# Rows of the gate product read from PSUM, one-hots made on two engines, and an earlier opening

### What is the reference?

```python
def block(xb):                                    # 128 tokens
    qh = (xb @ w_query).reshape(tb, 8, 2, 128)
    scores = einsum('thpc,hpnc->thpn', qh, keys)  # 8 heads, 2 halves, 128 keys
    val, idx = top_k(scores, 16)
    cand = val[:, :, 0, :, None] + val[:, :, 1, None, :]      # 16 x 16
    top_s, pos = top_k(cand, 16)
    ids = take_along_axis(cand_id, pos)           # 128 experts a token
    gate = softmax(top_s)
    act = gelu(einsum('ted,td->te', u_emb[ids], xb))
    return einsum('te,ted->td', gate * act, v_emb[ids])
```

### What does the change do?

Five edits.

1. **Rows in PSUM.** ACT copies `xn` of tiles 0, 1 and 2 into two PSUM banks each (`seat`), and from slot 6 of these tiles the dot reads its second operand from there. Tile 0's row lies in the banks of the build, those of tiles 1 and 2 one after the other in `ex_lone`. DVE waits for `seated` at these slots. Tile 3's dots read SBUF as before.
2. **One-hots.** In tile 1's build ACT makes one of the two one-hots of even batches and both of odd ones, as relu(1 - 2 (j - i)^2); DVE makes the other one of even batches: 16 instead of 64 of line 2919. Tile 2's build is as before.
3. **Opening.** The keys, the third chunk of query weights and the gain are loaded during the norm, the query weights have three rooms, and PE does the queries of chunks 0 and 1 and then their scores, before chunk 2.
4. **`choose`.** The one-hots of both halves in one instruction of 1024 elements, and the sums too; the two products without a wait between them.
5. **Window attention.** The negated sink stands as a 257th column beside negated logits; a minimum over all gives the shift, and ACT's exponential with scale -1 sums the sink's term with the rest. Lines 1750, 1755, 1756, 1774 and 1707 are gone; POOL puts the column in (`seat`), one small copy for each unit.

```diff
-    def loads(self, sp, keys):
-        sp.dma_start(self.keys, keys).then_inc(self.keys_loaded, 16)
-        for n in range(2, self.STEPS):
-            sp.wait_ge(self.product, 2 * n - 2)
-            self.ring.order(sp, self.w, n % PH, n % 2)
+    def loads(self, sp):
+        for n in range(3, self.STEPS):
+            sp.wait_ge(self.product, 2 * n - 4)
+            sp.dma_start(self.w.shaped(self.rooms[n % 3]), self.w.source(n % PH)).then_inc(self.chunk_loaded[n % 3], 16)
...
+        then(nc.vector.tensor_tensor(e4, self.hf[:, :, :].unsqueeze(3).to_broadcast([P, 2, n * TOPK, 16]),
+                                     self.core.c[:, C_ROW:C_ROW + 16].unsqueeze(1).unsqueeze(2).to_broadcast([P, 2, n * TOPK, 16]), ALU.is_equal))
         for k in range(2):
...
+            last = nc.vector.tensor_tensor(e, e, pair(self.fi[:, :, :], k).unsqueeze(2).to_broadcast([P, n, 16, 16]), ALU.mult)
+        then(last)
+        then(nc.vector.tensor_reduce(self.chosen(tile)[:, :, mine], e4, AX.X, ALU.add))
...
+SEATED_AT = 6
+SCALAR_KINDS, VECTOR_KINDS = ((0,), (0, 1)), ((1,), ())
...
+        seated_in = {FIRST: build, 1: lone, 2: lone}
...
-                u = u_row(tile, s)
-                nc.vector.tensor_tensor_reduce(u, u, xn[:, tile, :], 1.0, 0.0, ALU.mult, ALU.add, dot[:, tile % 2, s:s + 1]).then_inc(dotted, 1)
+                u, row = u_row(tile, s), xn[:, tile, :]
+                if tile in seated_in and s >= SEATED_AT:
+                    dve.wait_ge(seated, 2 * (tile + 1))
+                    row = seated_in[tile][:, :]
+                nc.vector.tensor_tensor_reduce(u, u, row, 1.0, 0.0, ALU.mult, ALU.add, dot[:, tile % 2, s:s + 1]).then_inc(dotted, 1)
...
+            def make_hots(m):
+                if m == 0:
+                    act.wait_ge(negated, 1)
+                if m >= HOTS:
+                    act.wait_ge(built, first_built(0) + m - HOTS + 2)
+                kinds = SCALAR_KINDS[m % 2]
+                for kind in kinds:
+                    for t in range(BATCH):
+                        at = BATCH * m + t
+                        last = nc.scalar.activation(hot(m, kind)[:, t, :], row_of, ACT.Square, bias=less[:, kind, at:at + 1])
+                then(last)
+                both = hot_rooms[m % HOTS][:, 0:len(kinds), :]
+                then(nc.scalar.activation(both, both, ACT.Relu, scale=-2.0, bias=1.0))
...
+            def seat(tile):
+                for half in range(2):
+                    nc.scalar.activation(seated_in[tile][:, half * 512:(half + 1) * 512], xn[:, tile, half * 512:(half + 1) * 512], ACT.Copy).then_inc(seated, 1)
...
             act.wait_ge(closed, 1)
             keep_acc(FIRST)
+            act.wait_ge(copied, 1)
+            seat(1)
             gelu_tile(1)
+            seat(2)
             keep_turned(0)
             for m in range(BATCHES):
+                make_hots(m)
                 scale_hots(0, m)
...
-            for n in range(PH):
+            for n in range(Query.FIRST):
                 query.queries(pe, n)
-                if n:
+            for n in range(Query.FIRST):
+                query.dots(pe, n)
+            for n in range(Query.FIRST, PH):
+                query.queries(pe, n)
+                if n > Query.FIRST:
                     query.dots(pe, n - 1)
```

More of the change, by code:

```diff
@@ L2553, with __init__ @@
     STEPS = 2 * PH
-    def __init__(self, nc, core, ctx, h, scores, keys, q):
+    FIRST = 2
+    def __init__(self, nc, core, ctx, h, scores, keys, keys_loaded, third, third_loaded, q):
         self.nc, self.ring, self.w, self.h, self.scores = nc, core.ring, core.ring.take(), h, scores
         self.base = self.ring.filled
-        self.keys_loaded, self.product, self.copied, self.scored, self.kept = (
-            nc.alloc_semaphore(f"qu_{n}") for n in ("keys_loaded", "product", "copied", "scored", "kept"))
+        self.keys_loaded = keys_loaded
+        self.rooms = [*self.ring.raw, third]
+        self.chunk_loaded = [*self.ring.loaded, third_loaded]
+        self.product, self.copied, self.scored, self.kept = (
+            nc.alloc_semaphore(f"qu_{n}") for n in ("product", "copied", "scored", "kept"))
         self.keys, self.q = keys, q
@@ L2768, in chores_after, with experts_rooms, stage_experts_loads, _ @@
     return [chore for n, chore in enumerate(chores) if (n + 1) * SLOTS // len(chores) - 1 == s]
-def stage_experts(nc, core, dense, xn, h, gain, keys, ids, gate, chosen, dot, u_emb, v_emb, out):
+def experts_rooms(dense):
+    return (dense[:, 15104:15104 + D], dense[:, 4096:6144].rearrange("p (n k) -> p n k", n=2 * PH))
+def stage_experts_loads(nc, core, dense, gain, keys, gain_loaded, keys_loaded, third, third_loaded):
+    gain_room, keys_room = experts_rooms(dense)
+    with core.stage() as ctx:
+        block = core.open_block(ctx)
+        @block.sync
+        def _(sp):
+            sp.dma_start(keys_room, keys).then_inc(keys_loaded, 16)
+            w = core.ring.plan[-1]
+            sp.dma_start(w.shaped(third), w.source(2)).then_inc(third_loaded, 16)
+            sp.dma_start(gain_room, gain.partition_broadcast(P)).then_inc(gain_loaded, 16)
+def stage_experts(nc, core, dense, xn, h, gain_loaded, keys_loaded, hots, third_loaded, ids, gate, chosen, dot, u_emb, v_emb, out):
     sem = lambda n: nc.alloc_semaphore(f"ex_{n}")
@@ L2807, in stage_experts @@
         staging = {FIRST: x(0), 1: raw_part(0), 2: raw_part(1), LAST: x(3)}
-        acc = {FIRST: banks(nc, ctx, "ex_lone", 2), 1: query.qp, 2: query.sp}
-        build_ps = banks(nc, ctx, "ex_build", 2)
+        lone = ctx.enter_context(nc.psum_tensor("ex_lone", [P, D], F32))
+        build = ctx.enter_context(nc.psum_tensor("ex_build", [P, D], F32))
+        halves = lambda pair: [pair[:, half * 512:(half + 1) * 512] for half in range(2)]
+        acc = {FIRST: halves(lone), 1: query.qp, 2: query.sp}
+        build_ps = halves(build)
+        seated_in = {FIRST: build, 1: lone, 2: lone}
         block = core.open_block(ctx)
@@ L2821, in _ @@
         def _(sp):
-            sp.dma_start(gb, gain.partition_broadcast(P)).then_inc(gloaded, 16)
-            query.loads(sp, keys)
+            query.loads(sp)
             v_blocks = v_emb.rearrange("(i j) d -> i j d", j=NK)
@@ L3041, in _ @@
                 query.keep_scores(act, n)
+            act.wait_ge(gained, 1)
+            seat(FIRST)
             for s in range(SLOTS):
```

137 lines of the change are left out of this document (73 added, 64 removed).

### What does the profiler show before the change?

The page is one execution under the profiler, slowest core; times in us unless marked ns, Lnnn a source line. Parts: engine busy times, 40 slices in busy tenths (PEclk is TensorE's granted clock), DMA queues, the critical chain, the costliest instruction groups (busy, mean ns, idle before and its releaser), DMA issues. The chain is left out here.

```text
span 3136.2 us, 31251 instructions
## 1 busy us (share of the span) xinstructions
PE 2507.4 (80%) x10649; PEld 1757.5 (56%) x10649; DVE 1875.1 (60%) x3739; ACT 879.9 (28%) x2181; POOL 1273.3 (41%) x960
## 2 busy tenths in 40 slices
PE   6998898987999889799999699977001337999996
PEld 4667887776767778796677544432001325444442
DVE  5664334534211871532463779999889989555556
ACT  3532333212121541332322143333001327111111
POOL 0003223433422123000002257777878883555565
PEclk9999998998999889899757899988555558999998
DMA  3221000222223002221001679999999995999998
GB/s 124 76 73 41 14 14 16 81 81 69 80 81 108 1 14 94 56 95 68 4 1 54 242 289 380 371 378 353 322 372 344 325 326 199 397 402 399 399 401 340
DMA packets 215787, 586.58 MB, mean 187 GB/s; under 512 B 21969, under 2 KB 75633, under 8 KB 215377
## 3 DMA queue, kind: packets, MB, share of 16 engines
q0 software_dynamic: 110592, 402.70, 34.5%
q1 hardware_dynamic: 105040, 181.94, 16.7%
HBM read 582.38 MB, written 2.20 MB: 186 GB/s over the span
## 5 line engine op out<-in xcount | busy, mean ns | idle before, releaser
L2841 POOL DMA_INDIRECT expert_weights<-in_peer_u,expert_ids x384 | 467.9, 1219 | 158.1 <-issue 114.3
L2898 DVE CUSTOM_DVE_ANT_0 expert_weights<-expert_weights,xn 128x1024 f32<-128x1024 f32 x384 | 458.7, 1224 | 58.3 <-DMA expert_weights<-in_peer_u,expert_ids 50.9
L3090 PE MATMUL ex_lone<-expert_weights,ex_diag 128*128 128x512 f32 x512 | 241.7, 625 | 41.1 <-issue 25.2
L3119 PE MATMUL qu_qp<-weights_raw,expert_weights 128*128 128x512 f32 x512 | 245.2, 601 | 5.7 <-DMA weights_raw<-in_peer_v 4.1
L3119 PE MATMUL qu_sp<-weights_raw,expert_weights 128*128 128x512 f32 x512 | 240.6, 592 | 0.0
L2984 ACT ACTIVATE ex_small<-expert_dots 128x1 f32<-128x1 f32 x256 | 51.1, 200 | 527.1 <-DVE expert_dots L2898 413.5
L3090 PEld LDWEIGHTS ex_lone<-expert_weights,ex_diag 128*128 128x128 f32 x512 | 100.4, 200 | 171.4 <-issue 167.9
L2841 POOL DMA_INDIRECT expert_weights<-in_peer_v,expert_ids x128 | 148.5, 1160 | 71.7 <-issue 61.5
L3119 PEld LDWEIGHTS qu_qp<-weights_raw,expert_weights 128*128 128x128 f32 x512 | 92.2, 189 | 141.3 <-issue 73.5
L3119 PEld LDWEIGHTS qu_sp<-weights_raw,expert_weights 128*128 128x128 f32 x512 | 97.3, 190 | 122.5 <-issue 122.5
L3103 PE MATMUL ex_build<-consts,expert_keys 128*128 128x128 f32 x4 | 1.4, 445 | 202.1 <-issue 193.1
(11 more groups left out here) (529 smaller groups left out, 6460.6 us busy)
## 6 DMA issues: line engine op xcount, KB each, us to landing
weights_raw<-in_peer_v SPq DMA_DIRECT2D x128, 512.0 KB
weights_raw<-in_a_w_in SPq DMA_DIRECT2D x24, 1024.0 KB
weights_raw<-in_b_w_in SPq DMA_DIRECT2D x16, 1024.0 KB
weights_raw<-in_peer_query SPq DMA_DIRECT2D x16, 1024.0 KB
weights_raw<-in_w_in SPq DMA_DIRECT2D x14, 1024.0 KB
weights_raw<-in_a_w_out SPq DMA_DIRECT2D x8, 1024.0 KB
weights_raw<-in_b_w_out SPq DMA_DIRECT2D x8, 1024.0 KB
expert_weights<-in_peer_u,expert_ids POOLq DMA_INDIRECT x384
```

Of the source, the lines that this page charges most:

```text
L2841: nc.gpsimd.indirect_dma_start(out=row, out_offset=None, in_=table, in_offset=bass.IndirectOffsetOnAxis(ap=ids[:, tile, s:s + 1], axis=0)) ...
L2898: nc.vector.tensor_tensor_reduce(u, u, xn[:, tile, :], 1.0, 0.0, ALU.mult, ALU.add, dot[:, tile % 2, s:s + 1]).then_inc(dotted, 1)
L3090: last = nc.tensor.matmul(acc[FIRST][half][:, :], diag[:, s % DIAGS, :], v_row(FIRST, s)[:, half * 512:(half + 1) * 512], start=False, sto ...
L3119: last = nc.tensor.matmul(acc[tile][half][:, :], w_t[:, k, b, :], v_block(b)[:, half * 512:(half + 1) * 512], start=False, stop=b == BLOCK ...
```

### How long did it take before?

| | us |
|---|---|
| median of 3 runs | 3122.65 (3117.72 to 3125.87) |
| the profiled execution | 3138.03 |
| its span | 3136.2 |

### Faster or slower?

Faster: a run takes 2.7% less time than it did.

The changed kernel takes **3034.06 us** (median of 4 runs, 3030.71 to 3040.95), the kernel before beside it 3120.18 (4 runs, 3114.58 to 3125.87): a ratio of 0.973, 95% interval [0.971, 0.976]. 3018 was forecast, with 2992 to 3064 as the range. The profiled execution took 3033.98 us, its span is 3032.1.

A forecast was written before the change was run, and what follows sets the result against it. POOL was taken to bound tiles 1 and 2, with DVE and POOL both full in tile 0. 11 + 8 + 22 + 64 = 105 us gave 3031 against the span 3136.2, 3018 against the median 3122.65; range 2992 to 3064.

The forecast's parts named there:

- The shift to the median: Whole kernel: the summed gain, taken off the profiled span for 3031, was taken off the median 3122.65 instead, for 3018 us.
- the 105: Whole kernel: the summed gain in us, 11 window attention + 8 opening + 22 tile 0 + 64 tiles 1 and 2.
- Window attention: Window attention stage: four small DVE instructions go, 32 x 0.35 us if DVE stays the bound; 11 us, bounds 5 and 14.
- Opening: Start of the retrieval layer: first search 7.2 us earlier, fused `choose` 0.5 more; 8 us, POOL's pause after 17 gathers unchanged.
- Tile 0: Tile 0's stage: DVE becomes the bound, floor 373 us plus 10 given back; 405 to 383, gain 22, bounds 4 and 35.
- Tiles 1 and 2: Gathers of tiles 1 and 2: released, paced by 400 GB/s, 1.31 instead of 1.56 us for each of 256; gain 64.
- The sign "POOL now idle before them on dots": Profile after, tiles 1 and 2: gathers near 0.94 us, with POOL waiting for dots before them.
- The rival of a late ACT: Tile 2: ACT becomes the bound; at 6.2 us a batch the build ends 40 us late, 3058 us; chance 0.10.
- Kept hold: Gathers beside dots: the hold stays despite PSUM; sum of gains 36, so 3087 us; chance 0.08.
- The memory case: Gathers: memory, not POOL, limits them at 370 GB/s, 1.42 us each; sum 65, so 3058 us; chance 0.04.
- Streaming of PSUM: DVE's dots: PSUM operand streams below an element a cycle; gain gone at 1.53 us a dot, 3369 at 2.2; chance 0.03.
- Waits for `seated`: Slot 6 of each tile: DVE stalls some 20 us as banks are freed late; sum about 50, 3073 us; chance 0.03.

The follow-up runs named there:

- the second profile: The kernel before, run again without an edit and profiled a second time: 3111.17 us in a single run, span 3109.4.
- half_first: The changed kernel, but tile 0's gathers from slot 8 on fetch 2 KB of each row instead of 4 KB: 3028.77 us in a single run.
- rows_in_sbuf: The changed kernel, but every dot reads its second operand from SBUF again, ACT's copies and DVE's waits kept: 3086.97 us, ratio 0.990 to before.

### Why the prediction came out as it did

**The mechanism held.** The hold of gathers by dots with two SBUF inputs, its absence with one in PSUM, and no price for it on DVE are all in the timeline. The Trainium skill, page "SBUF — State Buffer", section "Who interferes with whom", has the rule that a DVE instruction with at most one SBUF input stays out of GpSimd's way; by that rule, 0.94 us beside a dot: the trace agrees, in all 305 gathers that began beside one.

**The shift to the median failed.** The sum said 3136.2 - 105 = 3031 for the span, and it is 3032.1. That it fits to 1 us is in part luck: tile 0 gave 8 us more than its 22, the window attention 4 less than its 11, the rest and the stages ahead of the layer took some 5 back. The step that missed by size was taking the 105 off the median of before too, for 3018. "old stage less new pace" holds for the execution that the old stage is from. The new pace does not depend on how unlucky that execution was. Its 22 us stall and its long tile 1 went with 27 us more than the second profile, and neither is in the changed kernel's profiles; they were part of the 105. The step is argued from the profiles of two executions. From the second profile's stages the sum is 7 + 8.1 + 14.7 + 9.3 + 36.3 = 75, and the medians lie 86 apart. The forecast should have been built up of the new stages, 3031 + 1.8 = 3033.

**Term by term**, against the first profile:
- Window attention: 11 was too much, 7.0. The step "32 x 0.35 us if DVE stays the bound" was wrong for every second of the last 20 units, where DVE waits for PE, and for four of the first 11, which took 3.80 us all along; the lower bound of 5 had the right reason. The waits of DVE on PE's `wa_po` grew from 15.9 to 22.2 us.
- Opening: 8, measured 8.0 to the first gather. The pause was taken as unchanged; it went from 25.2 to 9.2 us, mostly because 14 of it was the one execution's stall, which the working saw only as "the first product is late".
- Tile 0: 405 to 383 forecast, 375.2 measured. Of 30 us, 15 went with that stall; edit 1 gives 10 to 13; `choose`, the rest (DVE's busy time fell by 7.7 us, where 7 were forecast). That DVE becomes the bound held, but for some 5 us of the transfers (half_first). The floor of 373 was all but reached, so the 10 us given back for engines that never mesh were 8 too many. Tile 0's wait of 12.6 us for ACT's exponential is in neither the second profile of before nor that of the changed kernel.
- Dots at 1.17 to 1.22 us: as taken.
- Tiles 1 and 2: 64 forecast, 63.7 measured (389.9 to 326.2 us), and for the reason given. The memory sets the pace: a row lands every 1.303 us, where 1.31 was taken, while POOL issues one every 1.26. The old side was 1.56 us for each of 256 gathers, 400 us; their landings now take 335. The dots of both stages took some 8 to 10 us less than that each time, since DVE enters them with rows in hand (tile 1's first had landed 9.9 us before its dot), and this nearly drops out of the difference. That tile 1's 184.8 us was from one execution, with 169.1 in the other, does not drop out: against the second profile the gain is 46 us.
- The sign "POOL now idle before them on dots" did not come: POOL is idle 0.30 us before each gather as ever, since the 16 rooms hold the backlog (at most 14 rows under way). The first gather is 13.1 us earlier in the span, not 19, for what the window attention and the stages ahead lack.
- ACT's build: 152 us forecast, 154 measured (2316.4 to 2470.6), 4 us before tile 2's last dot. The rival of a late ACT was close by.
- The rest: 553 taken as a block, 557.4 measured; the other profiles have 552 to 560, and one 566.

**The rivals.** Kept hold, priced at 3087: rows_in_sbuf makes that case, at 3086.97. The match is luck in its parts: tile 0 gave 5 us against the second profile of before where 4 were taken, tile 1 lost 11, tile 2 gave 11. The memory case: 406 GB/s over tiles 1 and 2 exclude 370. By the figure of about 358 GB/s in the Trainium skill, page "SBUF — State Buffer", section "Summary: rules for kernel authors", the time would have been some 3078; the measurement decides against it here. Streaming of PSUM: the dots of 1.22 us exclude it. Waits for `seated`: none is in the profile; ACT's copies for tile 1 begin at 2149.8, behind tile 1's first dot at 2148.4, and the six slots of grace cover them.

### What carries over to other kernels?

Where a gather shares its time with two-input instructions of DVE and POOL is full, put the input that stays the same in PSUM: here it cost 1.1 us of ACT a tile, nothing on DVE, and gave 53 us. See first which stage has POOL full, and what DVE does there besides: half the gain of tile 2 came only with the one-hots gone. Where the issue is no longer held, look at the way from issue to landing: if it grows from gather to gather, the memory is the next limit, however full POOL looks. And build a forecast from the new stages, with a second profile of the kernel before when its profiled execution lies above its median.

### What did the runs show that was not expected?

**What the hold costs hangs on the phase.** In the second profile of before, with all rows in SBUF, tile 1 ran for stretches without any hold:

```profile
2235.90 0.94 POOL L2841 DMA_INDIRECT expert_weights<-in_peer_u,expert_ids  x1 [0.31 <-issue]
2237.14 0.94 POOL L2841 DMA_INDIRECT expert_weights<-in_peer_u,expert_ids  x1 [0.30 <-issue]
...
2235.99 1.22 DVE L2898 CUSTOM_DVE_ANT_0 expert_weights<-expert_weights,xn 128x1024 f32<-128x1024 f32 x1
...
2237.26 1.22 DVE L2898 CUSTOM_DVE_ANT_0 expert_weights<-expert_weights,xn 128x1024 f32<-128x1024 f32 x1
```

These gathers start 0.09 and 0.12 us ahead of a dot and take 0.94 us beside it. In the two profiles of before every gather that starts between 0.16 us ahead of a dot and 0.02 us into it takes 0.93 to 0.96 us. Those that start 0.04 to 0.06 us into one, 66 and 74 of them, take 1.96 to 2.00: they end 0.81 us behind the dot, as do all that start later in it, up to 1.0 us. So DVE and POOL can fall into step at 1.25 us, and then two SBUF inputs cost nothing. A wait for a row or a one-hot between the dots can break the step. The mean gather of tile 1 was 1.21 us in the one profile and 1.09 in the other, and the stage 185 or 169 us. The section "Who interferes with whom" of the Trainium skill's page "SBUF — State Buffer" says that the order of issue decides who blocks. For the gather the trace agrees, by the 0.94 and 1.96 us above; a dot that starts second is not held by it and takes its 1.22 us. With PSUM the step no longer matters: over the profiles with whole rows that read PSUM there, tile 1 takes 157 to 161 us and tile 2, one-hots on ACT, 166.5 to 167.6. That falling into step is what made the executions of before differ by 16 us in tile 1 is read from two profiles alone and was not tried by itself.

**A gather costs POOL the same for half the bytes**, 0.946 us against 0.937 in the median.
